# The first feed-forward's TensorE step, reordered: high and low weights alternate (512, 256, 512, 256 columns) instead of 512, 256, 256, 512

## The chip, the cores and the metric

One core of a Trainium2 chip runs the whole program as one launch. The metric is the device time of an execution in microseconds (us), as the median of the runs.

## The reference

Two transformer blocks over 256 tokens of width 2048, in float32. The change touches only the feed-forward of the first block:

```python
hf = rmsnorm(x, g_ff[l])
x = x + jnp.square(jax.nn.relu(hf @ w_ff1[l])) @ w_ff2[l]
```

`w_ff1` is 2048 x 8192 and `w_ff2` is 8192 x 2048. Before it stand the first block's attention branches and a memory cross-attention. After it stands a second block of the same width with its own mixer and a gated feed-forward.

## The kernel before, in words

Every matrix product with weights is made in float32 accuracy from a fast matmul type: each operand is split into a high and a low part (`w_split`, halves `whi` and `wlo`; activations `act_a`, high and low beside each other, and `act_b_hi`, `act_b_lo`), and three products are summed: high by high, high by low, low by high.

Weights come in **groups**: two 128-row tiles of a matrix by 512 columns, 512 KB, one DMA. A group lands in a ring of four slots (`RING = 4`). ScalarE rounds it to `whi` (`round_group`, L864), VectorE subtracts and leaves `wlo` (`rest_to`, L1263, semaphore `lo_ready`), TensorE uses both and frees the slot with `group_done`, which is attached to the group's last matmul. ScalarE rounds group g+3 once group g-1 is done. So PE, ACT, DVE and the SP queue run through the same list of groups; one list of work items, walked by every engine (`walk`, `visit`), sets the order of everything, and the middle of the first feed-forward is a loop whose turns repeat one body.

In most products (`group`, L1092 to L1094) the activations are the stationary operand and the weights stream past, 512 columns in each matmul. In the **up** product of the first feed-forward (`up_part`, L1050 to L1053) it is the other way round: a 128x128 piece of the weights is stationary, and the activations of `act_a` stream. The high and the low activations of one 128-row tile `k` stand side by side, 256 columns each. A high weight piece is multiplied with all 512 columns (high and low activations), and goes to the 512 columns of a PSUM bank. A low weight piece is multiplied with the 256 high activation columns alone, and goes to columns 256 to 511 of the same bank. Columns 0 to 255 of the bank then hold high by high, and columns 256 to 511 the sum of the two small products; ScalarE takes the latter out, and VectorE adds, squares and splits the result into `act_b_hi` and `act_b_lo`.

One call of `up_part` goes over the features `f` (a bank each), and for each over the group's two tiles `kk`. I call the four matmuls of one `f` a **step**. A long matmul is one of 512 columns, a short one of 256. With four features to a group there are four steps in a group. The waits of a group (for its weights, its bank, the normalised activations) stand in `group` and `up_group`, ahead of its matmuls. There are 128 groups of the up product, so 512 steps, 1024 long and 1024 short matmuls. The down product (`act_b_hi`, `act_b_lo`) goes by L1092 to L1094 in between.

Of the kernel before, what the change touches and what calls it, by code (L numbers as in the profile page):

```python
# [37 lines left out]
SEQ = 256  # L38
NT = SEQ // P
D = 2048  # L40
KT = D // P
# [487 lines left out]
def two_blocks(nc, a, out):  # L529
    segments, groups = number(plan())  # L530
    ctx = ExitStack()
    with ctx:
        def sb(name, shape, dt=F32):
            return ctx.enter_context(nc.sbuf_tensor(name, shape, dt))
# [6 lines left out]
        act_a = sb("act_a", [P, KT, 2, SEQ], F32R)  # L541
# [3 lines left out]
        whi, wlo = w_split[:, 0], w_split[:, 1]  # L545
# [464 lines left out]
        def _(pe):  # L1010
# [8 lines left out]
            def up_group(c, i, s, turn):  # L1019


                of, early, late = c["banks_of"], (0, 1), (2, 3)
                if i == 0 and of == "up":
                    wait(pe, up_out, c["v"] - 1, turn.v)
                elif i == 0 and of == "aux":
                    for j in (c["last_j"] - 1, c["last_j"]):
                        pe.wait_ge(aux_out[j % 2], j // 2 + 1)
                elif not isinstance(of, str) and i < 2:
                    x = of[i]
                    if of[0]["c"] % 2:  # L1030
                        early, late = late, early
                    if i == 0:
                        wait(pe, chunk_out[x["c"] % 2], x["c"] // 2 + 1, turn.c2)
                        up_part(c, 0, s, early)
                        return
                    up_part(c, 1, s, early)
                    wait(pe, chunk_out[x["c"] % 2], x["c"] // 2 + 1, turn.c2)
                    up_part(c, 0, (s - 1) % RING, late).then_inc(group_done, 1)
                    up_part(c, 1, s, late).then_inc(group_done, 1)
                    return  # L1040
                up_part(c, i, s, early + late).then_inc(group_done, 1)

            def up_part(c, i, s, features):
                for f in features:
                    o = bank[4 * c["half"] + f]
                    for kk in range(2):
                        k = 2 * i + kk
                        w = slice(kk * CH + f * P, kk * CH + (f + 1) * P)
                        if kk == 0:
                            pe.matmul(o[:, :], whi[:, s, w], act_a[:, k].rearrange("p s t -> p (s t)"), start=k == 0, stop=False)  # L1050
                        ins = pe.matmul(o[:, SEQ:2 * SEQ], wlo[:, s, w], act_a[:, k, 0], start=False, stop=False)  # L1051
                        if kk == 1:
                            ins = pe.matmul(o[:, :], whi[:, s, w], act_a[:, k].rearrange("p s t -> p (s t)"), start=False, stop=k == KT - 1)  # L1053
                return ins

            def group(what, turn):
# [724 lines left out]
```

## Time and profile before

| | |
|---|---|
| median of three runs | 2642.11 us (2640.51 to 2642.15) |
| span of the profiled execution | 2638.5 us, 3.6 us under the median (what lies around the first and last instruction) |
| TensorE (PE) busy | 2624.1 us, 99%, 12676 matmuls |
| PE weight loads (PEld) busy | 2209.6 us, 84%, 12676 loads |
| VectorE (DVE) busy | 1695.3 us, 64% |
| ScalarE (ACT) busy | 1156.0 us, 44% |
| granted TensorE clock | 1.000 of full speed (2.4 GHz) |
| DMA | 183 GB/s mean over the span |

The profiled execution has its span and no separate device time; its place beside the median is the difference in the second row. "Busy" of PE adds up matmul records that overlap their neighbours, since matmuls are pipelined; how fast PE goes through them is read from the distance between the starts of two matmuls, not from their durations.

### The profile page before, as it was taken

To read this page: it belongs to the slowest core of one execution; us is meant where nothing else is said; L and a number is where in the kernel's file an instruction comes from. 1 tells how busy PE (TensorE), PEld (TensorE's weight loads), DVE (VectorE), ACT (ScalarE), POOL (GpSimd) and SP (SyncE) were. 2 spreads that over 40 slices of the span, in tenths; PEclk is the share of its full clock that TensorE was granted. 3 is DMA by queue.
4 is the path that set the end of the run, shared out by engine and by line. 5 is a ranking of instruction groups with operands and counts; after the bars stand their busy time and mean duration, and the time that the engine had idled before them with its cause. 6 is when DMAs were issued, how large, how long until landed. Compare 5 with 4: busy or idle time off the path is not lost.

```text
span 2638.5 us, 34553 instructions
## 1 busy us (share of the span) xinstructions
PE 2624.1 (99%) x12676; PEld 2209.6 (84%) x12676; DVE 1695.3 (64%) x2496; ACT 1156.0 (44%) x1549; POOL 7.4 (0%) x43
## 2 busy tenths in 40 slices
PE   9999999999999999999999999999999999999999
PEld 7978888888888888888888888888888888888887
DVE  7668765576767555655565687887755555555555
ACT  4333454534444444444444655454444444444433
POOL 0000000000000000000000000000000000000000
PEclk9999999999999999999999999999999999999999
DMA  7645556655546555655566566554466565666665
GB/s 228 182 152 176 145 167 221 194 182 177 176 152 192 192 187 190 194 191 186 188 198 207 177 206 185 156 152 144 153 200 191 190 191 190 191 191 191 191 191 168
DMA packets 262501, 483.67 MB, mean 183 GB/s; under 512 B 17738, under 2 KB 39172, under 8 KB 262020
## 3 DMA queue, kind: packets, MB, share of 16 engines
q1 hardware_dynamic: 262372, 482.37, 58.2%
q8 instruction: 61, 1.00, 0.2%
q14 instruction: 36, 0.29, 0.0%
q10 hardware_dynamic: 32, 0.01, 0.0%
HBM read 480.22 MB, written 2.10 MB: 183 GB/s over the span
## 4 chain that ended last, share of the span: by engine, by line
PE 97%; DVE 2%; ACT 0%; issue 0%; POOL 0%; DVEq 0%; POOLq 0%; ACTq 0%
PE bank L1092 26%; PE bank L1094 26%; PE bank L1093 26%; PE bank L1050 5%; PE bank L1053 5%; PE bank L1051 4%; PE bank L1180 2%; PE bank L1143 1%; DVE w_split L1263 1%; PE bank L1213 1%; PE bank L1196 1%; PE bank L1190 0%; PE bank L1215 0%; PE bank L1078 0%; DVE act_a L1495 0%
## 5 line engine op out<-in xcount | busy, mean ns | idle before, releaser
L864 ACT ACTIVATE w_split<-w_raw 128x1024 fp32r<-128x1024 f32 (+2 forms) x920 | 960.2, 1047 | 1234.7 <-PE bank L1094 999.3
L1263 DVE TENSOR_TENSOR w_split<-w_raw,w_split 128x1024 fp32r<-128x1024 f32 (+2 forms) x920 | 1089.2, 1205 | 409.9 <-ACT w_split L864 404.9
L1092 PE MATMUL bank<-w_split,act_a 128*128 128x512 f32 (+2 forms) x1888 | 733.7, 389 | 2.3 <-DVE w_split L1263 2.2
L1094 PE MATMUL bank<-w_split,act_a 128*128 128x512 f32 (+2 forms) x1888 | 724.0, 383 | 0.0
L1093 PE MATMUL bank<-w_split,act_a 128*128 128x512 f32 (+2 forms) x1888 | 723.3, 383 | 0.0
L1092 PE MATMUL bank<-w_split,act_b_hi 128*128 128x512 f32 x1240 | 486.6, 392 | 0.0
L1094 PE MATMUL bank<-w_split,act_b_lo 128*128 128x512 f32 x1240 | 483.2, 390 | 0.0
L1093 PE MATMUL bank<-w_split,act_b_hi 128*128 128x512 f32 x1240 | 482.8, 389 | 0.0
L1092 PEld LDWEIGHTS bank<-w_split,act_a 128*128 128x128 f32 x1888 | 354.8, 188 | 68.4 <-issue 3.3
L1094 PEld LDWEIGHTS bank<-w_split,act_a 128*128 128x128 f32 x1888 | 354.5, 188 | 67.3
L1093 PEld LDWEIGHTS bank<-w_split,act_a 128*128 128x128 f32 x1888 | 355.1, 188 | 63.2
L1094 PEld LDWEIGHTS bank<-w_split,act_b_lo 128*128 128x128 f32 x1240 | 232.8, 188 | 48.8
L1092 PEld LDWEIGHTS bank<-w_split,act_b_hi 128*128 128x128 f32 x1240 | 232.9, 188 | 48.0 <-DVE w_split L1263 0.8
L1093 PEld LDWEIGHTS bank<-w_split,act_b_hi 128*128 128x128 f32 x1240 | 233.0, 188 | 47.4
L1051 PEld LDWEIGHTS bank<-act_a,w_split 128*128 128x128 f32 x1024 | 192.4, 188 | 45.3
L1050 PE MATMUL bank<-act_a,w_split 128*128 128x512 f32 x512 | 202.6, 396 | 0.7 <-DVE w_split L1263 0.7
L1053 PE MATMUL bank<-act_a,w_split 128*128 128x512 f32 x512 | 202.4, 395 | 0.0
L1051 PE MATMUL bank<-act_a,w_split 128*128 128x256 f32 x1024 | 201.5, 278 | 0.0
L1438 DVE TENSOR_TENSOR xres<-bank,xres 128x512 f32<-128x512 f32 x118 | 76.0, 686 | 89.7 <-PE bank L1094 89.7
L1436 DVE SCALAR_TENSOR_TENSOR xres<-bank,small,xres 128x512 f32<-128x512 f32 x64 | 45.1, 747 | 92.2 <-PE bank L1094 92.2
L1050 PEld LDWEIGHTS bank<-act_a,w_split 128*128 128x128 f32 x512 | 97.3, 190 | 1.3 <-issue 1.0
L1003 ACT ACTIVATE s_sb<-s_sb,small 128x128 f32<-128x128 f32 (+1 forms) x96 | 40.1, 427 | 129.9 <-DVE small L1538 129.9
(213 smaller groups left out, 1237.0 us busy)
## 6 DMA issues: line engine op xcount, KB each, us to landing
w_raw<-in_w_ff SPq DMA_DIRECT2D x256, 512.0 KB, 3.9
w_raw<-in_w_in SPq DMA_DIRECT2D x208, 512.0 KB, 4.0
w_raw<-in_w_gate SPq DMA_DIRECT2D x88, 512.0 KB, 4.3
w_raw<-in_w_up SPq DMA_DIRECT2D x88, 512.0 KB, 4.4
w_raw<-in_w_down SPq DMA_DIRECT2D x88, 512.0 KB, 4.6
w_raw<-in_w_out SPq DMA_DIRECT2D x64, 512.0 KB, 4.3
w_raw<-in_w_in SPq DMA_DIRECT2D x24, 368.0 KB, 3.5
w_raw<-in_w_dsa_o SPq DMA_DIRECT2D x16, 512.0 KB, 4.7
```

Of the source, the lines that this page charges most:

```text
L864: nc.scalar.activation(whi[:, s, 0:w], raw[:, s, 0:w], ACT.Copy).then_inc(hi_ready, 1)
L1003: ins = nc.scalar.activation(v, src, ACT.Exp, bias=s_("nmax", u % 2 * 2 + t, u % 2 * 2 + t + 1), scale=1.0, accum_out=total)
L1050: pe.matmul(o[:, :], whi[:, s, w], act_a[:, k].rearrange("p s t -> p (s t)"), start=k == 0, stop=False)
L1051: ins = pe.matmul(o[:, SEQ:2 * SEQ], wlo[:, s, w], act_a[:, k, 0], start=False, stop=False)
L1053: ins = pe.matmul(o[:, :], whi[:, s, w], act_a[:, k].rearrange("p s t -> p (s t)"), start=False, stop=k == KT - 1)
L1092: pe.matmul(o, x_hi, rhs_hi, start=k == 0, stop=False)
L1093: pe.matmul(o, x_hi, rhs_lo, start=False, stop=False)
L1094: ins = pe.matmul(o, x_lo, rhs_hi, start=False, stop=k == c["kt"] - 1)
L1180: ins = pe.transpose(b[:, kk * SEQ + t * P:kk * SEQ + (t + 1) * P], src[:, t, what["col"] + kk * P:what["col"] + (kk + 1) * P], ident[:, :])
L1263: v_e.tensor_tensor(wlo[:, s, 0:w], raw[:, s, 0:w], whi[:, s, 0:w].bitcast(F32), ALU.subtract).then_inc(lo_ready, 1)
L1436: ins = v_e.scalar_tensor_tensor(x, b[t], s_("rstd_sq", t, t + 1), x, ALU.mult, ALU.add)
L1438: ins = v_e.tensor_tensor(x, b[t], x, ALU.add)
```

## The change

In a step the matmuls were high weights of tile 0 (512 columns), low weights of tile 0 (256), low weights of tile 1 (256), high weights of tile 1 (512). Now they are high and low weights of tile 0, then high and low weights of tile 1. The same four products go to the same bank. The first matmul of a bank's sum starts it (`start`), as before; the last one, which carries `stop` and, in the last step, the `group_done` increment, is now a low one of 256 columns.

```diff
                     for kk in range(2):
                         k = 2 * i + kk
                         w = slice(kk * CH + f * P, kk * CH + (f + 1) * P)
-                        if kk == 0:
-                            pe.matmul(o[:, :], whi[:, s, w], act_a[:, k].rearrange("p s t -> p (s t)"), start=k == 0, stop=False)
-                        ins = pe.matmul(o[:, SEQ:2 * SEQ], wlo[:, s, w], act_a[:, k, 0], start=False, stop=False)
-                        if kk == 1:
-                            ins = pe.matmul(o[:, :], whi[:, s, w], act_a[:, k].rearrange("p s t -> p (s t)"), start=False, stop=k == KT - 1)
+                        pe.matmul(o[:, :], whi[:, s, w], act_a[:, k].rearrange("p s t -> p (s t)"), start=k == 0, stop=False)
+                        ins = pe.matmul(o[:, SEQ:2 * SEQ], wlo[:, s, w], act_a[:, k, 0], start=False, stop=k == KT - 1)
                 return ins
```

On TensorE, at the place where the first group of an up product follows the last product before it (memory attention's output), the kernel before has these rows. `bank` is PSUM, and "x2" is two matmuls alike in a row:

```order
L1093 MATMUL bank<-w_split,act_b_hi 128x512
L1094 MATMUL bank<-w_split,act_b_lo 128x512
L1050 MATMUL bank<-act_a,w_split 128x512 [waits chunk_out1,lo_ready,aux_out0]
L1051 MATMUL bank<-act_a,w_split 128x256 x2
L1053 MATMUL bank<-act_a,w_split 128x512
L1050 MATMUL bank<-act_a,w_split 128x512
L1051 MATMUL bank<-act_a,w_split 128x256 x2
L1053 MATMUL bank<-act_a,w_split 128x512
L1050 MATMUL bank<-act_a,w_split 128x512 [waits lo_ready,aux_out1]
```

The changed kernel has these at the same place (its lines stand three lower from here on):

```order
L1090 MATMUL bank<-w_split,act_b_hi 128x512
L1091 MATMUL bank<-w_split,act_b_lo 128x512
L1049 MATMUL bank<-act_a,w_split 128x512 [waits chunk_out1,lo_ready,aux_out0]
L1050 MATMUL bank<-act_a,w_split 128x256
L1049 MATMUL bank<-act_a,w_split 128x512
L1050 MATMUL bank<-act_a,w_split 128x256
L1049 MATMUL bank<-act_a,w_split 128x512
L1050 MATMUL bank<-act_a,w_split 128x256
L1049 MATMUL bank<-act_a,w_split 128x512
L1050 MATMUL bank<-act_a,w_split 128x256
L1049 MATMUL bank<-act_a,w_split 128x512 [waits lo_ready,aux_out1]
```

What moved is one matmul in each step: the second high one stands ahead of the second low one. Every wait is still ahead of the same high matmul, and no row came or went. The rows of ScalarE, VectorE, GpSimd and the SP queue are the same in both kernels, waits included, but for their line numbers.

## Rows read from the trace of the kernel before

**Rows 1.** The page: busy share of engines, and PE by 40 slices with its clock.

```profile
PE 2624.1 (99%) x12676; PEld 2209.6 (84%) x12676; DVE 1695.3 (64%) x2496; ACT 1156.0 (44%) x1549; POOL 7.4 (0%) x43
PE   9999999999999999999999999999999999999999
PEclk9999999999999999999999999999999999999999
```

**Rows 2.** The page: the chain that ended last, by engine.

```profile
PE 97%; DVE 2%; ACT 0%; issue 0%; POOL 0%; DVEq 0%; POOLq 0%; ACTq 0%
```

**Rows 3.** Waits (us in total, times, longest), of PE and of ACT.

```profile
PE bank L1092 <- DVE w_split L1263: 2.2, 2, 1.4
PE bank L1050 <- DVE w_split L1263: 0.7, 1, 0.7
ACT w_split L864 <- PE bank L1053: 191.6, 128, 4.1
```

**Rows 4.** Windows of an up stretch and the down stretch behind it; us, busy (instructions).

```profile
905.20:949.78 44.58, 44.58 (x257) 38.91 (x256) 29.16 (x31) 21.05 (x26) 0.00 (x0) 1.00 0.62 190
949.78:993.30 43.52, 43.52 (x193) 36.05 (x192) 22.07 (x21) 16.99 (x16) 0.00 (x0) 1.00 0.60 191
```

**Rows 5.** Timeline of PE at both ends of that up stretch: start, us, engine, line.

```profile
904.97 0.39 PE L1094 MATMUL bank<-w_split,act_b_lo 128*128 128x512 f32 x1
905.20 0.39 PE L1050 MATMUL bank<-act_a,w_split 128*128 128x512 f32 x1
905.42 0.40 PE L1051 MATMUL bank<-act_a,w_split 128*128 128x256 f32 x2
905.66 0.40 PE L1053 MATMUL bank<-act_a,w_split 128*128 128x512 f32 x1
905.89 0.40 PE L1050 MATMUL bank<-act_a,w_split 128*128 128x512 f32 x1
...
949.08 0.40 PE L1050 MATMUL bank<-act_a,w_split 128*128 128x512 f32 x1
949.32 0.39 PE L1051 MATMUL bank<-act_a,w_split 128*128 128x256 f32 x2
949.78 0.39 PE L1092 MATMUL bank<-w_split,act_b_hi 128*128 128x512 f32 x1
```

**Rows 6.** Timeline of the weight loads (PEld) of the first of these steps.

```profile
904.97 0.19 PEld L1050 LDWEIGHTS bank<-act_a,w_split 128*128 128x128 f32 x1
905.20 0.41 PEld L1051 LDWEIGHTS bank<-act_a,w_split 128*128 128x128 f32 x2
905.54 0.19 PEld L1053 LDWEIGHTS bank<-act_a,w_split 128*128 128x128 f32 x1
905.66 0.19 PEld L1050 LDWEIGHTS bank<-act_a,w_split 128*128 128x128 f32 x1
```

**Rows 7.** Timeline of PE near the program's end, where 24 short matmuls follow twelve long ones.

```profile
2632.14 0.39 PE L1108 MATMUL bank<-w_split,act_b_lo 128*128 128x512 f32 x1
2632.36 0.28 PE L1106 MATMUL bank<-w_split,act_b_hi 128*128 128x256 f32 x1
2632.47 0.28 PE L1107 MATMUL bank<-w_split,act_b_hi 128*128 128x256 f32 x1
2632.59 0.28 PE L1108 MATMUL bank<-w_split,act_b_lo 128*128 128x256 f32 x1
...
2635.11 0.28 PE L1108 MATMUL bank<-w_split,act_b_lo 128*128 128x256 f32 x1
```

**Rows 8.** All matmuls of lines 1051 and 1053: duration ns min/median/max.

```profile
L1051 PE MATMUL bank<-act_a,w_split x1024: 274/278/286, 792.3 to 1455.8; 128*128 128x256 f32 x171
L1053 PE MATMUL bank<-act_a,w_split x512: 394/395/398, 792.5 to 1455.9; 128*128 128x512 f32 x171
```

**Rows 9.** Timeline of ACT, then of DVE, on two successive groups in that stretch.

```profile
944.41 1.06 ACT L864 ACTIVATE w_split<-w_raw 128x1024 fp32r<-128x1024 f32 x1 [1.73 <-PE bank L1053]
947.19 1.06 ACT L864 ACTIVATE w_split<-w_raw 128x1024 fp32r<-128x1024 f32 x1 [1.72 <-PE bank L1053]
...
948.28 1.23 DVE L1263 TENSOR_TENSOR w_split<-w_raw,w_split 128x1024 fp32r<-128x1024 f32 x1 [1.56 <-ACT w_split L864]
```

## The prediction

> **What bounds the kernel now.** I read the page's busy shares first. PE is at 99%, at nine tenths or more in each of the 40 slices, and its granted clock is at full speed (2.4 GHz) all along [rows 1]. A busy PE says little by itself, so I went to the chain that ended last: PE holds 97% of it [rows 2]. Then to the waits: the whole up product, all 128 groups of it, shows one wait of PE for weights, of 0.7 us; the largest entry anywhere is 2.2 us in two [rows 3]. PE is fed everywhere that the change touches. The time of this part is therefore the sum of the distances between matmul starts, and the question becomes whether the order of long and short matmuls alters those distances.
>
> For this the windows give exact means. An up stretch of 256 matmuls, 64 steps, begins at 905.20 and is followed at 949.78 by the down product: 44.58 us, so 44.58 / 64 = 696.6 ns a step [rows 4, 5]. (The window counts one record more, the one that begins on its edge.) The down stretch behind it has 192 long matmuls in 43.52 us: 226.7 ns each [rows 4]. For short ones alone the trace has one place, the last matmuls of the program: from 2632.59 to 2635.11 there are 21 distances in 2.52 us, 120.0 ns each [rows 7]. At 2.4 GHz, 512 columns are 213.3 ns and 256 columns are 106.7 ns, so a long and a short matmul both cost their columns plus 13.3 ns. It is a price for each matmul, whatever its length.
>
> **The change part by part.** Nothing is added and nothing removed: 4 matmuls and 4 weight loads a step, with the same operands, 512 steps, and the other engines' rows are unchanged. Three things differ.
>
> *The lengths' order.* If each matmul had the price of its own kind, a step would be 2 x 226.7 + 2 x 120.0 = 693.3 ns in either order. The trace has 696.6 [rows 4, 5], so mixing the lengths costs 3.3 ns a step beyond that. (The short price is good to half a nanosecond, 0.01 us in 21 distances; so the 3.3 is good to about 1 ns.) Where in the step it sits no row tells. What a mixed step has and the two pure streams lack is a change of length, and there are two now: long to short and short to long. After the change there are four (the next step begins with a long one again). If the 3.3 ns belong to the changes of length, they double: +3.3 ns x 512 = +1.7 us. That is the term I take. Its bounds: if the 3.3 ns have another cause (the banks, the half-width output), the order does nothing, 0 us; if they sit between the two neighbouring shorts, which are no longer neighbours, they go: -1.7 us. A second bound below comes from the end of the program: the first short matmul behind a long one is followed after 0.11 us, 2632.36 to 2632.47, the next after 0.12 [rows 7]. That is 0.01 us less, as finely as the rows tell. Now both shorts of a step stand behind a long one, so one more could have this: -10 ns x 512 = -5.1 us. I don't take it, because today's step has one such short too, and its pair of shorts takes 905.42 to 905.66, 0.24 us [rows 5], what two cost alone.
>
> *The weight loads.* Each load begins with the matmul before its own: the load of the first low piece at 905.20, where the first long one starts; the load of L1053 at 905.54, within the pair of shorts; the next L1050's at 905.66 with L1053 [rows 5, 6]. So the array holds one set ahead and no more. The loads that must fit under a short matmul are two a step before (the second low, the second high) and two after (the second high, the next step's first high); under a long one two and two. The load's record is 0.19 us, longer than a short's 0.120, and still 24 shorts in a row keep their 120.0 ns, each with a load under it [rows 6, 7]. So a load behind a short costs nothing that it does not cost already, and no debt builds up over neighbours that alternation could pay off. Cost: 0.
>
> The Trainium skill, "TensorE: Matmul & The Clock Gate", section "LDWEIGHTS (loading the stationary operand)", puts a load at its columns / 1.2 GHz, here an estimated 107 ns, which a short matmul's 256 columns just cover. By that rule alone every kind of neighbour is covered in both orders, and the sum would be 0, 2642.1 us, instead of the +1.7 us that I take from the rows. The trace agrees that shorts in a row do not pay for their loads beyond the common price.
>
> *The release of the slot.* `group_done` now hangs on a short matmul, of 278 ns by its record against 395 [rows 8]. It starts one short's distance, 120 ns, before the step's end, where the long one started 0.23 us before it [rows 5]; the ends come within some 10 ns of each other. ScalarE waits for this in each of the 128 groups [rows 3]. It would not matter anyway: a round begins every 2.78 us with 1.7 us of idle time ahead of it and takes 1.06, VectorE's part takes 1.23 [rows 9], and the product is needed three groups (8.3 us) after the release. That leaves some 6 us of cover for a shift of 0.01 us. Without that cover a shift would cost itself once a group, 128 x 0.01 = 1.3 us.
>
> Sum: +1.7 us on a span of 2638.5, so 2640.2; with the 3.6 us between that span and the median of the runs shown, **2643.8 us**.
>
> **The rivals.**
>
> *Faster: the price at a change of length is a gain, not a cost.* The first short behind a long is followed after 0.11 us instead of 0.12 [rows 7], and the first long of the stretch after 0.22 us [rows 5], under the mean of 0.227. If alternation gave each short 110 ns and left each long at 226.7, a step would be 673.4 ns, 23.2 less: -11.9 us, 2630.2 us. It decides from -10.3 ns a step (0.2% of the time). For it: these rows. Against it: today's step contains both patterns and is still dearer than the pure ones by 3.3 ns, so a short distance at one place is paid back at the next; the starts in the records seem to shift by a few ns and not the work. Chance 0.07.
>
> *Slower: a long matmul between two shorts is a dear one.* At 949.08 a long one that has a short behind it is followed only after 0.24 us, 949.32 [rows 5]. Such longs are one of two now, and will be both. If all longs took 0.24 and all shorts the 0.12 of [rows 7], a step would be 720 ns, +23.4 x 512 = +12.0 us, 2654.1 us. The mechanism would be that the load behind it and the refill of the moving stream, long after short, meet at each long matmul. It decides from +10.3 ns a step. For it: the one row; and no triple short-long-short stands anywhere in the trace, so its price is unmeasured. Against it: the other long in the same stretch, at 905.20, has a short behind it as well and took 0.22 [rows 5], so the mean is far under 0.24; and short to long and long to short both stand in today's step, within the 696.6. Chance 0.07.
>
> *Nothing that can be measured*: the forecast and its near cases, from -5.1 to +3.4 us, chance 0.86. Of these the +1.7 is only a little likelier than 0. That a wait takes over has no room in this: PE's supply has some 6 us of cover, and the supply is asked for no more per us than before.
>
> **How the numbers follow.** The likeliest case gives 2643.8. Its own range goes from the -5.1 us bound to twice the taken term, +3.4 us: 2637.0 to 2645.5. The runs of before alone scatter by 1.6 us. Above, where the bound is the nearer one, I add that, 2647.1; below, the bound is far from the value taken and needs no addition. Rounded outward it is 2637 to 2648, which holds nearly all of the 0.86 and leaves out the two rivals' prices. A measurement of this kernel tells about 0.2%, 5.3 us, from no change. Faster by more than that: the faster rival, 0.07. Slower: the slower rival, 0.07. Within: 0.86.
>
> **What would show it.** In the changed trace the stretch of 256 up matmuls (it was 44.58 us) should take 44.79 us at +3.3 ns a step, 44.58 at 0, 43.10 with the faster rival and 46.08 with the slower; the down stretch behind it stays at 43.52. The load of each piece should still begin with the matmul ahead of its own. PE should show no new wait in the up product, ScalarE should still wait in 128 groups, for the low matmul's line now, and the granted clock should stay at full speed. The prediction is wrong if the mixed order has a price of its own for a triple that the trace of before lacks, more than 10 ns a step in either direction, or if the time moves outside the up stretches, which no row of before speaks for.

## The result, and the profile after

The changed kernel takes 2644.61 us (median of 21), the kernel before 2640.55 us (median of 21, in the same sessions): ratio 1.0014, interval 1.0008 to 1.002. That is 4.1 us by the medians, or 0.15%, slower. It lies within the 0.2% that I called no change, and within the range; the sign is the forecast one, and the size is not: I had +1.7 us. Of all the executions behind this document two stand far off the rest, one of a later run (4753 us, mean granted clock 0.73) and one of the kernel before (11142 us, 0.22), and they count in no comparison.

The span went from 2638.5 to 2642.9 us. The page of the kernel after, part 1 (busy us, share, instructions) and the granted clock in 40 slices, against [rows 1]:

```profile
PE 2628.5 (99%) x12676; PEld 2211.4 (84%) x12676; DVE 1695.2 (64%) x2496; ACT 1156.3 (44%) x1549; POOL 7.4 (0%) x43
PEclk9999999999999999999999999999999999999999
```

Same instructions, same clock, PE busy 4.4 us longer; DVE and ACT unchanged. The waits of the kernel after, of PE and of ACT, against [rows 3]:

```profile
PE bank L1089 <- DVE w_split L1260: 2.9, 2, 2.0
PE bank L1049 <- DVE w_split L1260: 0.7, 1, 0.7
ACT w_split L864 <- PE bank L1050: 195.3, 128, 4.1
```

PE still waits once in the whole up product, 0.7 us, and ScalarE in the 128 groups. So the time is in the distances between matmuls. The windows of the kernel after (length in us, busy and instructions of each engine, clock, DMA share, GB/s): 75 steps of the early up product, then the stretch and the down stretch of [rows 4]:

```profile
809.64:861.63 51.99, 51.99 (x302) 45.46 (x301) 35.94 (x52) 23.18 (x28) 0.00 (x0) 1.00 0.63 196
905.18:950.39 45.21, 45.21 (x258) 39.24 (x256) 29.16 (x31) 21.07 (x26) 0.00 (x0) 1.00 0.59 188
950.39:993.97 43.58, 43.58 (x194) 36.04 (x193) 22.07 (x21) 16.98 (x16) 0.00 (x0) 1.00 0.57 190
```

This is the finding. 64 steps in 45.21 us are 706.4 ns a step, 9.8 over the 696.6 of before. But the early stretch, which comes of the same lines, has 75 steps in 51.99 us: 693.2 ns a step, below before, and within 0.1 ns what two long and two short matmuls cost in streams of their own. The last 32 steps of that early stretch even stand in the first turn of the loop: they are the very instructions that take 706.4 ns in the later turns. The timeline of PE at the two places (start, us, engine, line; the first two rows are of the early stretch):

```profile
809.63 0.39 PE L1049 MATMUL bank<-act_a,w_split 128*128 128x512 f32 x1
809.97 0.40 PE L1049 MATMUL bank<-act_a,w_split 128*128 128x512 f32 x1
...
905.52 0.40 PE L1049 MATMUL bank<-act_a,w_split 128*128 128x512 f32 x1
905.87 0.40 PE L1049 MATMUL bank<-act_a,w_split 128*128 128x512 f32 x1
906.23 0.40 PE L1049 MATMUL bank<-act_a,w_split 128*128 128x512 f32 x1
906.58 0.40 PE L1049 MATMUL bank<-act_a,w_split 128*128 128x512 f32 x1
```

From one long matmul to the next is 0.34 or 0.35 us in the early stretch, always; in the later one it goes 0.35, 0.36, 0.35 and round again. By the unrounded starts of the trace these distances are 343 and 350 ns in turn in the first, and 350, 361 and 349 ns in turn in the second: one repeats with every step, the other with every one and a half. I call them the fast and the slow rhythm. The sum: six later stretches at 0.63 us more each (45.21 against 44.58) and half a one at its end give 4.1 us, the down stretches behind them 6 x 0.06 = 0.4 (43.58 against 43.52), the early 96 steps give back 96 x 3.3 ns = 0.3. That is 4.2 of the 4.4 us between the spans.

### The profile page after: what moved, and what is told of

Read it like the earlier page. It is cut to its first block, busy times and chain, and to the rows that moved or that the text cites. A ratio compares the mean times of both kernels' runs of the same rounds, so it can differ in the third digit from the quotient of the medians.

```text
span 2642.9 us, 34553 instructions
## 1 busy us (share of the span) xinstructions
PE 2628.5 (99%) x12676; PEld 2211.4 (84%) x12676; DVE 1695.2 (64%) x2496; ACT 1156.3 (44%) x1549; POOL 7.4 (0%) x43
## 4 chain that ended last, share of the span: by engine, by line
PE 97%; DVE 2%; ACT 0%; issue 0%; POOL 0%; DVEq 0%; POOLq 0%; ACTq 0%
PE bank L1089 26%; PE bank L1091 26%; PE bank L1090 26%; PE bank L1049 9%; PE bank L1050 5%; PE bank L1177 2%; PE bank L1140 1%; DVE w_split L1260 1%; PE bank L1210 1%; PE bank L1193 1%; PE bank L1187 0%; PE bank L1212 0%; PE bank L1075 0%; DVE act_a L1492 0%; DVE stage L1378 0%
## 5 line engine op out<-in xcount | busy, mean ns | idle before, releaser
L1049 PE MATMUL bank<-act_a,w_split 128*128 128x512 f32 x1024 | 361.2, 398 | 0.7 <-DVE w_split L1260 0.7
L1050 PE MATMUL bank<-act_a,w_split 128*128 128x256 f32 x1024 | 286.9, 280 | 0.0
L1049 PEld LDWEIGHTS bank<-act_a,w_split 128*128 128x128 f32 x1024 | 192.3, 188 | 48.1 <-issue 1.0
L1050 PEld LDWEIGHTS bank<-act_a,w_split 128*128 128x128 f32 x1024 | 193.2, 189 | 0.3
L1492 DVE SCALAR_TENSOR_TENSOR act_a<-bank,gains,act_a 128x256 fp32r<-128x256 f32 x80 | 34.8, 479 | 15.5 <-ACT act_a L978 11.3
```

Of the source, the lines that this page charges most:

```text
L1492: ins = v_e.scalar_tensor_tensor(lo[:, kk], b[:, kk * SEQ:(kk + 1) * SEQ], gains[:, g0 + kk:g0 + kk + 1], hi[:, kk].bitcast(F32), ALU.mult ...
```

## Experiments

Each was timed against the kernel before in the same session: the first four in one, then four, two and two. Every ratio below is within 0.3% of 1, so the readings rest on the lengths of stretches in the profiles. A step is given as the mean over a stretch. "Stretch" is the one that begins near 905 us, behind the down product; in each profile the other five whole ones are within 0.01 us of it.

**One matmul more ahead of each stretch that follows another product.** In the alternating kernel and in the kernel before:

```diff
                     if i == 0:
                         wait(pe, chunk_out[x["c"] % 2], x["c"] // 2 + 1, turn.c2)
+                        pe.matmul(bank[4 * c["half"] + early[0]][:, 0:P], ident[:, :], ident[:, :], start=True, stop=True)
                         up_part(c, 0, s, early)
                         return
```

> The alternating order with one extra 128-column identity matmul (result overwritten at once) ahead of the first long matmul of each up chunk that follows the down product. The trace of the changed kernel has two rhythms of the same code: 693.3 ns a step where transposes stand ahead of the stretch, 706.4 ns where the down product's long matmuls do. Theory 1 (what stands ahead of a stretch sets the rhythm, and it is kept to the stretch's end): the later stretches go to 693.3 ns a step, 64 steps in 44.38 us instead of 45.21; the time falls by 416 x 13.1 ns = 5.4 us and pays some 0.15 us for each of 8 extra matmuls, so about 2640.4 us. Rival (the later stretches are slower for what runs beside them, DMA, ScalarE or VectorE, or for the loop they stand in): they stay at 706.4 ns a step, and the time rises by the extra matmuls to about 2645.8 us.

> The kernel before with the same extra matmul at the same places. Its stretches behind transposes and behind the down product both have 696.6 ns a step, so theory 1 expects 696.6 ns still, and the time up by the price of 8 extra matmuls alone, about 1.2 us: 2641.8 us. If the extra matmul itself were a gain of another kind (for the loads, say), this kernel would gain too. A step under 696 ns here would speak against theory 1.

Measured: 2647.23 us with the alternating order (ratio 1.0025, 1.0016 to 1.0035), 2642.27 us with the old (1.0007, 0.9998 to 1.0016). The old order keeps its 696.6 ns a step, and pays 1.7 us for eight extra matmuls, 0.22 each. Windows of the alternating one, 75 early steps and then the stretch, whose first step includes 0.09 us of the entry:

```profile
811.64:864.64 53.00, 53.00 (x302) 45.98 (x301) 35.95 (x52) 23.18 (x28) 0.00 (x0) 1.00 0.62 192
908.37:953.67 45.30, 45.30 (x260) 39.32 (x258) 29.16 (x31) 21.07 (x26) 0.00 (x0) 1.00 0.59 187
```

This was the miss that taught the most. The later stretches stay in the slow rhythm, against my theory as I had put it. But the early one, 51.99 us before, now takes 53.00, 706.7 ns a step: it went from fast to slow, though it still stands behind the same transposes. So the kind of neighbour does not by itself set the rhythm, and neither does the loop. What runs beside is much the same in the rows of both (VectorE 35.95 against 35.94 us, ScalarE 23.18 in both, DMA share 0.62 against 0.63). Whether it was the extra matmul that turned the early stretch is not shown: two profiles of one program, further down, differ in the same way. The time fits: 2644.6 + 1.7 + 96 x 13.1 ns = 2647.6 us. (The profiled execution took 2649.10; its up product begins 1.9 us later than the changed kernel's, for a reason told under "The number".)

**Other mixtures of the same matmuls.** Rotated (512, 512, 256, 256), and grouped (eight long, eight short):

```diff
 # rotated
                 for f in features:
                     o = bank[4 * c["half"] + f]
-                    for kk in range(2):
+                    for low in range(2):
+                        for kk in range(2):   # low == 0: the long one, low == 1: the short one
 ...
 # grouped
-                for f in features:
-                    for kk in range(2):
+                for low in range(2):
+                    for f in features:
+                        for kk in range(2):
 ...
```

> Both long matmuls of a step, then both short ones (512, 512, 256, 256). As an endless row this is the order of the kernel before, begun one place earlier; the number of changes of length is two a step. Theory 2 (a price for each change of length, 1.7 ns): 696.6 ns a step, 2640.6 us. Theory 1 in its strong form (the row behind an entry is all that matters, so the place at which the row is begun can lock another rhythm): anything from 693.3 to 706.4 ns, and the same in all stretches behind the down product. The recorded forecast's reading, price by change, gives 2640.6 as well; it falls if the step is not 696.6.

> All long matmuls of a group (8), then all its short ones (8): two changes of length in 16 matmuls instead of 8 (before) or 16 (changed). Theory 2 (price by change of length): 2 x 1.7 / 4 = 0.8 ns a step over the pure 693.3, so 694.1 ns, 128 groups x 10 ns = 1.3 us less than before: 2639.3 us. Theory 1: in such long rows of one kind no rhythm of the mixture can hold, near 693.3 ns as well, 2638.9 us. Rival (the short ones in a row pay for their loads): more than 696.6 ns, slower than before.

Measured: rotated 2640.54 us (1.0001, 0.9992 to 1.001), 696.5 ns a step, in all stretches. Begun one place earlier, the same endless row costs the same. Grouped 2641.55 us (1.0004, 0.9995 to 1.0013), 44.70 us for the 64 steps, 698.4 ns a step. My price for each change of length expected 694.1, below before; it came out above. Timeline of PE in the grouped kernel:

```profile
929.43 1.12 PE L1051 MATMUL bank<-act_a,w_split 128*128 128x256 f32 x8
930.38 2.00 PE L1053 MATMUL bank<-act_a,w_split 128*128 128x512 f32 x8
932.22 0.52 PE L1051 MATMUL bank<-act_a,w_split 128*128 128x256 f32 x3
```

Eight shorts take 0.95 us, 0.01 less than 8 x 120.0 ns. The eight longs behind them take 1.84 us, 0.03 more than 8 x 226.7 ns. So the time came out where the rival had it, but not for its reason: the shorts in a row pay nothing for their loads. The cost is on the longs that follow shorts, and it is not over with the first of them: by the unrounded starts the first five are 6, 9, 2, 6 and 4 ns late, the next three not at all.

**Four long, four short.** The grouped order, over two features at a time.

> Four long matmuls, then four short ones. With rows of eight, the trace of the grouped run shows what a change from short to long leaves behind: the next longs are 6, 9, 2, 6 and 5 ns over 226.7, and after a change from long to short the first shorts are 7 and 1 ns under 120. Adding this up for rows of four: 6 + 9 + 2 + 6 - 7 - 1 = 15 ns in two steps, some 7 ns a step (its first group, which is split so, shows 5.6): 699 to 701 ns a step, against 696.6 with rows of two and 698.4 with rows of eight, so 1.2 to 2.3 us over before, 2641.8 to 2642.9 us. Theory 2 (a price for each change of length) would give 693.3 + 1.7 = 695.0 ns, 2639.7 us.

Measured: 2643.12 us (1.0009, 1.0 to 1.0018), 64 steps in 44.88 us, 701.2 ns a step. That is just above the 699 to 701 that the sum over the tail of a change gave, and not the 695.0 of a fixed price. With rows of two, four and eight a step costs 696.5, 701.2 and 698.4 ns: not in order of the number of changes (2, 1 and 0.5 a step). So the distance to the next matmul depends here on several matmuls back.

**Other beginnings of the alternating stretches.** The old order in the first step (of the first two banks, and again of the last two: 14 steps of 512, not 7 as the expectation says), a short matmul ahead, or two identity matmuls ahead:

```diff
 # first step old                 (in up_part; the rest of the steps alternate)
+                    old = i == 0 and c["half"] == 1 and not isinstance(c["banks_of"], str) and f == features[0]
+                    for n, (kk, low) in enumerate(((0, 0), (0, 1), (1, 1), (1, 0)) if old else ((0, 0), (0, 1), (1, 0), (1, 1))):
 ...                            (low == 0 takes whi, low == 1 takes wlo)
 # short first                    (in up_group, ahead of up_part)
+                        if c["half"] == 1:
+                            pe.matmul(bank[4 + early[0]][:, SEQ:2 * SEQ], wlo[:, s, early[0] * P:(early[0] + 1) * P], act_a[:, 0, 0], start=True, stop=True)
 # two ahead                      (the same place)
+                        if c["half"] == 1:
+                            pe.matmul(bank[4 + early[0]][:, 0:P], ident[:, :], ident[:, :], start=True, stop=True)
+                            pe.matmul(bank[4 + early[0]][:, 0:P], ident[:, :], ident[:, :], start=True, stop=True)
```

> The alternating order, with the old order (512, 256, 256, 512) in one step only: the first of each stretch that follows the down product (7 steps of 512). Theory 1, in the form that the first four runs leave (TensorE carries a state from matmul to matmul, and alternation can be caught in either of two rhythms by what went before, be it transposes or not): another beginning can catch the 693.3 ns rhythm, or the 706.4 one again, nothing between, and the same in all seven stretches. If it catches the first: 416 x 13.1 = 5.4 us less than the changed kernel, 2639.1 us, and 64 steps in 44.38 us. If the second: 2644.6 us. Rival (every step has its own price, by its order alone): 505 steps of the new order cost what they did, 2644.5 us, and the first three stretches at 693.3 remain unexplained.

> The alternating order with one extra short matmul (256 columns, fast type, its result overwritten at once) ahead of each stretch behind the down product, so that a stretch begins with a short one. Theory 1: one of the two rhythms again, the same in all seven; with the fast one 2639.2 + 7 x 0.12 = 2640.0 us, with the slow one 2644.6 + 0.8 = 2645.4 us. The trace of the first run shows that an extra identity matmul turned even the three early stretches, so no side is favoured. Rival (own price by order alone): 2645.4 us.

> The alternating order with two identity matmuls instead of one ahead of each stretch behind the down product, and none ahead of the very first stretch. The first three stretches are as in the changed kernel, so 693.3 ns a step is expected there again. Behind the down product theory 1 expects one of the two rhythms, the same in all seven stretches: 2639.2 + 7 x 0.3 = 2641.3 us with the fast one, 2644.6 + 2.1 = 2646.7 us with the slow. Rival (the down product's long matmuls as neighbours make the slow rhythm): always slow.

Measured: first step old 2645.68 us (1.0017, 1.0008 to 1.0026), 706.2 ns a step; short first 2646.64 us (1.0019, 1.001 to 1.0028), 706.7; two ahead 2643.23 us (1.0007, 0.9998 to 1.0016). The first two lie 1.1 and 1.2 us over the 2644.6 and 2645.4 of the slow case; their times at a full mean clock reach from 2644.3 to 2645.8 and from 2645.0 to 2647.1 us, and in the profile of short first the early stretches are slow too (75 steps in 53.00 us), which the expectation did not count. Windows of two ahead, 75 early steps and the stretch:

```profile
809.88:862.88 53.00, 53.00 (x303) 46.02 (x301) 35.96 (x52) 23.18 (x28) 0.00 (x0) 1.00 0.61 191
906.82:951.29 44.47, 44.47 (x260) 39.28 (x259) 29.01 (x31) 20.90 (x26) 0.00 (x0) 1.00 0.60 189
```

Now it is the other way round: 44.47 us behind the down product, 694.8 ns a step (its first step with the entry's 0.09; without it 693.4), and 706.7 early. I had expected 693.3 early, since nothing ahead of that place was changed: a miss, and a strange one.

**The same program again.** It decides whether the early stretch of that kernel is slow by its code.

> The kernel with two extra identity matmuls, word for word, once more. Its eleven times of the first run stand in two heaps, 2641.9 to 2642.3 and 2643.2 to 2643.8 us, 1.3 us apart, and the three early stretches (96 steps), with nothing changed ahead of them, had 707.7 ns a step in its profile against 694 in the changed kernel's. 96 x 13.1 ns = 1.26 us. Theory 1 (two rhythms, and which one is caught can differ from execution to execution of one program): a profile of the same program can show 694 ns in those three stretches, and then its time is in the lower heap; the seven later ones have 694.7 again. Rival (the early stretches of this program are always in the slow rhythm, for where its instructions lie): 707.7 in every profile, and the two heaps have another cause.

Measured: 2642.3 us (1.0007, 0.9998 to 1.0017). Windows of its profile, the same two:

```profile
809.57:861.57 52.00, 52.00 (x302) 45.48 (x301) 35.95 (x52) 23.19 (x28) 0.00 (x0) 1.00 0.64 196
905.48:949.94 44.46, 44.46 (x259) 39.21 (x258) 29.01 (x31) 20.90 (x26) 0.00 (x0) 1.00 0.60 189
```

One program, two executions: 53.00 and 52.00 us for the same 75 early steps. The profiled executions took 2643.64 and 2642.26 us, and the unprofiled times stand in heaps 1.3 us apart as well. The two profiles are of two chips, but both heaps are in the times of each session, at a mean clock of 1.000. So which rhythm is caught can change with nothing in the program changed.

The two traces also show where they part: at the one wait of PE in the up product, between its second and its third step. Windows of three pairs ahead of that wait and of ten pairs behind it, first of the profile of two ahead and then of the same program again, with PE's row at the wait from each:

```profile
792.58:793.64 1.06, 1.06 (x7) 1.00 0.42 158
795.06:798.59 3.53, 3.53 (x23) 1.00 0.78 183
792.51:793.57 1.06, 1.06 (x7) 1.00 0.43 166
794.99:798.46 3.47, 3.47 (x22) 1.00 0.75 181
```

```profile
794.63 0.47 PE L1052 MATMUL bank<-act_a,w_split 128*128 128x512 f32 x1 [0.72 <-DVE w_split L1263]
794.57 0.47 PE L1052 MATMUL bank<-act_a,w_split 128*128 128x512 f32 x1 [0.72 <-DVE w_split L1263]
```

Ahead of the wait both have the slow rhythm (1.06 us for three pairs; the fast one would be 1.04), and so have all seven profiles whose up product begins with plain alternation, the changed kernel's among them. Behind it one has 353 ns a pair and the other 347, and each keeps that through two rows of eight transposes to the end of the early stretches. PE resumes there when VectorE's weights come, which need not be at the same ns in each execution. That this moment decides the rhythm fits both traces, but no run changed it alone.

**The rotated step as a beginning.** 512, 512, 256, 256 at the two places where the old step stood:

```diff
-((0, 0), (0, 1), (1, 1), (1, 0)) if old
+((0, 0), (1, 0), (0, 1), (1, 1)) if old
```

> The alternating order, with 512, 512, 256, 256 in the first step of each stretch behind the down product: no instruction more than before, another beginning. Theory 1: all seven stretches in one of the two rhythms. If the fast one (693 to 695 ns a step), this kernel beats both: 3.3 ns x 512 = 1.7 us under the kernel before, 2638.9 us. If the slow one, 2644.6 us. Nothing told so far says which; two beginnings gave the slow one (directly, and with one old step), and two identity matmuls gave the fast one. Rival (own price by order alone): 2644.6 us.

Measured: 2639.17 us (0.9995, 0.9986 to 1.0004), the stretch in 44.41 us (693.9 ns a step). Seven of its eleven times lie between 2638.7 and 2639.2, where 2638.9 was expected; 16 of the 21 of the kernel before, in the same session, lie between 2640.1 and 2640.7. Its median lies 1.4 us below the kernel before's, but the interval still holds 1. The profiled execution is one of the slower ones, 2640.44 us: its early stretches are in the slow rhythm (53.00 us for 75 steps), and that takes back nearly all of the gain.

**One of the two rotated steps, and rotated steps at all beginnings.** In the run above the pairs behind the first rotated step were of the slow rhythm, and those behind the second of the fast one.

```diff
 # one rotated
-                    old = i == 0 and c["half"] == 1 and not isinstance(c["banks_of"], str) and f == features[0]
+                    old = i == 0 and c["half"] == 1 and not isinstance(c["banks_of"], str) and f == features[0] and features[0] == (2 if c["banks_of"][0]["c"] % 2 else 0)
 # all starts
+                    old = i == 0 and f == features[0]
```

> As the run with the rotated first step, with the first of its two rotated steps a stretch alone (the first step of the first two banks); the one at the first step of the last two banks has the alternating order again. In that run's trace the distances behind the first rotated step were 233, 118, 240, 120, 236, 114 ns, the slow rhythm, and behind the second 233, 117, 231, 113, the fast one. Theory 1: with the first alone the slow rhythm holds to each stretch's end, 706.4 ns a step, about 2644.6 us. Rival (the beginning's first matmuls alone decide, or the rotated step helps by its own price): 694 ns, 2639.2 us.

> As the run before, with the rotated step (512, 512, 256, 256) now at the start of every up chunk, the early ones too (in a chunk that begins behind another product it stands twice, at the first step of the first two banks and of the last two: so it was in the run before as well, 14 steps of 512, and not one a stretch as its words say). In the run before the first rotated step left the slow rhythm and the second one the fast, in all seven later stretches, and its times stood in two heaps, 2638.7 to 2639.2 and 2640.4 to 2640.6 us, as the early stretches caught the one or the other. Theory 1: where a rotated step sends a rhythm depends on the state that it meets, so the early stretches now have one definite rhythm or still two; the heaps vanish only if the new beginnings lead both states to one. The later stretches can change too, since their second half now has a rotated step in its middle. Bounds: all fast 2638.9 us, all slow 2645.3 us; I expect a mixture, about 2640. Rival (a rotated step is a repair that always gives the fast rhythm): 2638.9 us, one heap.

Measured: one rotated 2644.49 us (1.0014, 1.0005 to 1.0022), 706.3 ns a step, as theory 1 had it. All starts 2642.52 us (1.0005, 0.9996 to 1.0014), with eleven of its twelve times in one heap, 2642.2 to 2642.6: one heap, but 2.5 us above the mixture that I expected, and no repair, as the rival had it. Here the middle of each later stretch has a rotated step, where the next chunk begins. Timeline of PE around it, and the windows from step 9 to there and from behind it to the end:

```profile
927.43 0.40 PE L1053 MATMUL bank<-act_a,w_split 128*128 128x512 f32 x1
927.78 0.39 PE L1053 MATMUL bank<-act_a,w_split 128*128 128x512 f32 x1
928.12 0.63 PE L1053 MATMUL bank<-act_a,w_split 128*128 128x512 f32 x2
928.59 0.40 PE L1051 MATMUL bank<-act_a,w_split 128*128 128x256 f32 x2
928.82 0.40 PE L1053 MATMUL bank<-act_a,w_split 128*128 128x512 f32 x1
929.17 0.40 PE L1053 MATMUL bank<-act_a,w_split 128*128 128x512 f32 x1
929.53 0.40 PE L1053 MATMUL bank<-act_a,w_split 128*128 128x512 f32 x1
929.88 0.40 PE L1053 MATMUL bank<-act_a,w_split 128*128 128x512 f32 x1
```

```profile
911.48:928.12 16.64, 16.64 (x98) 14.55 (x97) 11.99 (x13) 7.31 (x7) 0.00 (x0) 1.00 0.71 225
928.82:950.73 21.91, 21.91 (x126) 19.01 (x125) 13.40 (x14) 10.03 (x13) 0.00 (x0) 1.00 0.62 191
```

24 steps in 16.64 us are 693.3 ns each; the 31 behind the one rotated step, in 21.91 us, are 706.8 each. PE does not stall, the clock is full on both sides, and the DMA share is even higher on the fast side. A single step flips the rhythm, here from fast to slow, where in the run with two rotated steps a stretch the second one flipped it from slow to fast.

## Why the prediction was right or wrong

**What bounds the kernel** was read rightly: the whole of the up product has 0.7 us of waiting before and after, and the change went into the distances between matmul starts. Not all of it went into the up stretches: the down stretch behind one was to stay at 43.52 us and takes 43.58, 0.4 us in all.

**The weight loads** cost nothing of their own by the rows. They still begin with the matmul ahead of their own; timeline of PEld in the kernel after, in the slow rhythm:

```profile
905.18 0.19 PEld L1050 LDWEIGHTS bank<-act_a,w_split 128*128 128x128 f32 x1
905.41 0.19 PEld L1049 LDWEIGHTS bank<-act_a,w_split 128*128 128x128 f32 x1
905.52 0.19 PEld L1050 LDWEIGHTS bank<-act_a,w_split 128*128 128x128 f32 x1
```

The same loads stand in the fast rhythm at exactly the pure price, so a load under a short matmul is covered. The Trainium skill, "TensorE: Matmul & The Clock Gate", section "Back-to-back issue gap", gives N / 2.4 + 2.5 ns for a matmul by itself, an estimated 215.8 and 109.2 ns for N of 512 and 256; the rows have 226.7 and 120.0 in streams of one length [rows 4, 7], 11 ns more for either. The section also says that load and matmul set the distance together; no run here separates the two, since every matmul has its load.

**The release of the slot** went as argued: no new wait of PE, and ScalarE waits for the short matmul's line in 128 groups.

**The lengths' order** is the term that failed, and with it the mechanism of the sum; that the sign and the range held is luck. The step was: "If the 3.3 ns belong to the changes of length, they double: +3.3 ns x 512 = +1.7 us." There is no fixed price for a change of length. The grouped and the four-by-four orders, with fewer changes, cost more than the old one (698.4 and 701.2 ns against 696.6), where that rule asked for 694.1 and 695.0. Alternation has not one price but two: 693.3 ns, 3.3 under before, and 706.4 to 706.8 ns, 9.8 to 10.2 over it. The changed kernel had 416 of its 512 steps in the second: 416 x 9.8 ns = +4.1 us, and 96 in the first (all but the two ahead of the wait), -0.3 us, with 0.4 us more on the down product's longs behind a stretch, for +1.7 forecast. The bounds that I gave for the term, -5.1 and +3.4 us, left the measured +4.1 outside. Counted from 2640.55, the range of the likeliest case would have ended at 2644.0, under the measured 2644.61; what kept the time inside the range is the base, which was too high, and the scatter added on top.

**The number** is nearer than it deserves. 2643.8 stood on a median of three runs; the median of 21 is 2640.55. The executions recorded since lie 1.7 to 1.9 us over their spans and not 3.6. By the same sum on that footing I would have said 2642.3, and 2644.61 was measured. The 3.6 us set the span of one kind of execution against the median of another. In the four later sessions 38 of the 109 times of the kernel before stand in a second heap, 2641.9 to 2642.5 us; 36 of these have a mean granted clock of 0.999, and no time of the first heap has. Two of my three runs stood in that heap, and the profile did not. Three profiles (rotated, first step old, short first) are of such executions and show where the clock falls. The rows are of the same 3 us near the program's start: rotated, then the kernel before, then the alternating order with one matmul more ahead (us, PE busy and matmuls, clock, DMA share, GB/s):

```profile
10.50:13.50 3.00, 3.00 (x8) 0.50 1.05 386
10.50:13.50 3.00, 3.00 (x16) 1.00 1.05 381
10.50:13.50 3.00, 3.00 (x8) 1.00 1.06 389
```

At 0.50, the 1.2 GHz level, PE gets through 8 matmuls where it gets through 16 at full clock; just ahead of it PE had waited 1.96 us for its first weights. The up products of these three profiles begin at 793.9 to 794.0 us, 1.5 to 1.6 later than the changed kernel's 792.35. The profile of the third row has 8 matmuls as well, though its clock is shown as 1.00, and its up product begins at 794.25. This has nothing to do with the order of the up product's matmuls.

**The rivals.** The slower one (a long matmul between two shorts is dear) had the place and the sign. Longs of the slow rhythm take 233, 241 and 236 ns in turn, against 226.7, and their shorts 118, 120 and 113, against 120.0; it priced all longs at 240 with no gain on the shorts, 12.0 us. It decided from 10.3 ns a step, and 9.8 fell just short. The faster one (alternation is cheaper) has its sign in the 96 early steps, at 3.3 ns of its 23.2: there the shorts gain less than it said, and the longs pay some of it back, 230 to 233 ns each. That both would be found in one profile I did not consider; I had taken one price for one order.

**What stays open.** The runs show that something is carried over from matmul to matmul, that alternation can hold it in either of two rhythms for a whole stretch of 64 steps, and that a single step, two identity matmuls at a stretch's entry, or the execution alone can decide which. What it is that is carried, in TensorE or in what feeds it, and why rows of two have one rhythm only, no record of the trace tells. Nor is it shown why the changed kernel's 21 times show no early stretch in the slow rhythm (their upper heap, four times near 2646.2, has the clock of 0.999), when kernels with the same instructions ahead of it often do.

## What to carry to other kernels

Where PE hardly ever waits, the order of matmuls of different lengths still moved the time, here by up to 2% of that part (693.3 to 706.8 ns a step): take the mean step over a long stretch, in several stretches and more than one execution, before a price is put on an order. A price worked out from neighbours alone (so much for each change) was wrong here even in its direction. An order whose step is the same in every stretch (512, 256, 256, 512) is worth more than one that is 0.5% better in some places and 1.4% worse in others, unless something holds it in the good state; two rotated steps at the beginning of a stretch did that behind the down product, for 1.4 us of the whole, which these runs cannot tell from nothing. And a span may be set against a median only if both are of the same kind of execution: here a few microseconds at half clock near the program's start made 1.6 us between two executions of one kernel.

## What was not expected of the hardware

- The same lines, with the same operands' shapes, at the full granted clock and without a wait, ran at 693.2 and at 706.4 ns a step in one execution; and one program's early stretch took 52.00 us in one execution and 53.00 in another.
- Behind eight short matmuls, long ones are late for five matmuls (8 longs in 1.84 us against 1.81), not for one.
- In a stream of one length, a matmul of this fast type with its own weight load costs its columns at 2.4 GHz plus 13.3 ns, for 512 columns (226.7 ns) as for 256 (120.0).
